# Expert weights in 8192-byte runs, with transposes that read every second column

**Profiler page.** The page is one execution under the profiler, slowest core; times in us unless marked ns, Lnnn a source line. Parts: engine busy times, 40 slices in busy tenths (PEclk is TensorE's granted clock), DMA queues, the critical chain, the costliest instruction groups (busy, mean ns, idle before and its releaser), DMA issues.

```text
span 1165.3 us, 13476 instructions
## 1 busy us (share of the span) xinstructions
PE 1092.0 (94%) x5198; PEld 482.9 (41%) x5198; DVE 264.1 (23%) x567; ACT 156.5 (13%) x262; POOL 11.4 (1%) x26
## 2 busy tenths in 40 slices
PE   5999989999999999999999789999999999999996
PEld 4998663333333333333333453333333333333332
DVE  3665842111111111111111641111111111111114
ACT  4635511000100010001001110000000100010001
POOL 1000000000000000000000000000000000000000
PEclk9999979999999999999999979999999999999998
DMA  9846685999999999999999999999999999999993
GB/s 290 272 135 252 222 337 186 385 409 408 410 410 409 409 410 410 409 410 410 410 409 403 409 353 330 405 409 409 409 409 409 410 410 409 410 410 410 410 410 156
DMA packets 123697, 430.67 MB, mean 370 GB/s; under 512 B 7997, under 2 KB 21613, under 8 KB 123666
## 3 DMA queue, kind: packets, MB, share of 16 engines
q1 hardware_dynamic: 121970, 424.42, 93.2%
q0 software_dynamic: 1696, 5.85, 1.4%
HBM read 429.18 MB, written 1.06 MB: 369 GB/s over the span
## 4 chain that ended last, share of the span: by engine, by line
PE 88%; DVE 7%; ACT 3%; issue 1%; DMA 1%; DVEq 0%; POOL 0%; SPq 0%; POOLq 0%
PE bank L830 57%; PE bank L863 10%; PE bank L812 5%; PE bank L541 4%; PE bank L560 2%; PE bank L562 2%; PE bank L561 2%; DVE xT L1451 2%; ACT arena L939 2%; PE bank L876 1%; PE bank L555 1%; DVE slot_r L1142 1%; DMA ring<-w_in_dram 1%; DVE small L1331 1%; DVE x_sb L1337 1%
## 5 line engine op out<-in xcount | busy, mean ns | idle before, releaser
L830 PE MATMUL bank<-ring,arena 128*64 128x512 f32 x2048 | 446.5, 594 | 2.1 <-DVE arena L1422 2.1
L830 PEld LDWEIGHTS bank<-ring,arena 128*64 128x64 f32 x2048 | 144.2, 137 | 299.5 <-issue 299.5
L830 PE MATMUL bank<-ring,xT 128*64 128x512 f32 x1024 | 226.8, 595 | 0.0
L863 PE MATMUL bank<-xT,arena 128*128 128x512 f32 x256 | 118.4, 605 | 28.7 <-DVE xT L1451 28.7
L1445 DVE TENSOR_TENSOR xT<-xT,bank 128x512 f32<-128x512 f32 x32 | 22.0, 688 | 524.9 <-PE bank L830 524.9
L830 PEld LDWEIGHTS bank<-ring,xT 128*64 128x64 f32 x1024 | 70.7, 137 | 133.3 <-issue 133.3
L863 PEld LDWEIGHTS bank<-xT,arena 128*128 128x128 f32 x256 | 46.0, 189 | 102.8 <-DVE xT L1451 56.9
L939 ACT ACTIVATE arena<-bank 128x512 f32<-128x512 f32 (+1 forms) x67 | 39.8, 594 | 303.0 <-PE bank L812 262.5
L1103 ACT ACTIVATE xT<-bank 128x512 f32<-128x512 f32 x32 | 19.1, 597 | 431.2 <-PE bank L830 431.1
L1451 DVE COPY xT<-bank 128x512 f32<-128x512 f32 x32 | 22.1, 692 | 220.0 <-PE bank L830 220.0
L812 PE MATMUL bank<-x_sb,arena 128*64 128x512 f32 x272 | 64.2, 593 | 0.7 <-DVE arena L1398 0.7
(11 more groups left out here) (187 smaller groups left out, 625.5 us busy)
## 6 DMA issues: line engine op xcount, KB each, us to landing
ring<-w_gate_dram SPq DMA_DIRECT2D x128, 1024.0 KB, 18.2
ring<-w_up_dram SPq DMA_DIRECT2D x128, 1024.0 KB, 18.3
ring<-w_down_dram SPq DMA_DIRECT2D x128, 1024.0 KB, 18.4
ring<-w_in_dram SPq DMA_DIRECT2D x12, 1024.0 KB, 11.0
ring<-w_out_mix_dram SPq DMA_DIRECT2D x4, 1024.0 KB, 4.9
ln_par<-ln_g_dram POOLq DMA_DIRECT2D x4, 512.0 KB, 6.7
ln_par<-ln_b_dram POOLq DMA_DIRECT2D x4, 512.0 KB, 7.6
x_sb<-x_dram SPq DMA_DIRECT2D x2, 512.0 KB, 4.1
```

The costliest lines, as they stand in the source:

```text
L830: last = mm(dst[SLOTS * h:SLOTS * (h + 1), :], lhs[:, k % 4, SLOTS * (k // 4):SLOTS * (k // 4 + 1)], ring[:, slot, D * kk + HALF * h:D * k ...
L863: last = mm(acc[t][h][:, :], scatT[:, t, h, :], y_sb, start=False, stop=True, skip_group_check=True)
```

**Starting point.**

| what | value |
|---|---|
| time, median of 3 runs | 1167.13 us (1165.65 to 1168.86) |
| span of the profiled execution | 1165.3 us |
| TensorE matmuls, busy | 1092.0 us, 94% |
| TensorE weight loads, busy (beside the matmuls) | 482.9 us, 41% |
| VectorE / ScalarE busy | 264.1 us (23%) / 156.5 us (13%) |
| chain that ended last: PE, DVE, ACT, DMA | 88%, 7%, 3%, 1% |
| bytes moved | 430.67 MB in 123697 packets |
| weight loads of an expert matrix, 128 each | 1024 KB, 18.2 to 18.4 us from issue to landing |

**Computes.**

```python
def grouped_moe(x, w_router, router_bias, w_gate, w_up, w_down):
    ...
    for e in range(N_EXPERTS):
        h = jax.nn.silu(xt @ w_gate[e]) * (xt @ w_up[e])
        y = y + gates[:, e:e + 1] * (h @ w_down[e])
    return y.reshape(B, S, D).astype(x.dtype)
```

**Patch.** The rows of a unit are dealt out in pairs: partition p gets rows 2p and 2p + 1 of the unit's 256, one run of 8192 bytes in HBM, instead of rows p and p + 128, two runs of 4096. The contraction index that a streaming matmul sees on partition p is then 2p or 2p + 1, so the transposes of the gathered tokens and of the hidden activations take every second column of a block of 256, instead of 128 neighbouring columns.

```diff
-            weights = [[A[w][layer].rearrange("e (u k p) n -> (e u) p k n", k=2, p=P)
+            weights = [[A[w][layer].rearrange("e (u p k) n -> (e u) p (k n)", k=2, p=P)
                         for w in ("w_gate", "w_up", "w_down")] for layer in range(DEPTH)]
...
-                    sp.dma_start(ring[:, slot, :].rearrange("p (k n) -> p k n", k=2),
-                                 src.rearrange("o p k n -> (o p) k n")).then_inc(landed[slot], 16)
+                    sp.dma_start(ring[:, slot, :], src.rearrange("o p n -> (o p) n")).then_inc(landed[slot], 16)
...
+            def of_pair_rows(src, j):
+
+                return src[:, 2 * P * (j // 2):2 * P * (j // 2 + 1)].rearrange("p (n k) -> p k n", k=2)[:, j % 2, :]
+
...
-                    last = transpose(bank[7][:, P * j:P * (j + 1)], xg[:, P * j:P * (j + 1)])
+                    last = transpose(bank[7][:, P * j:P * (j + 1)], of_pair_rows(xg, j))
...
-                    last = transpose(bank[6][:, P * i:P * (i + 1)], hidden[:, P * i:P * (i + 1)])
+                    last = transpose(bank[6][:, P * i:P * (i + 1)], of_pair_rows(hidden, i))
```

**Effect.** Run time stayed within half a per cent, up by 0.38%.

| | before | changed |
|---|---|---|
| median of 10 runs each | 1167.39 us (1165.65 to 1171.37) | 1171.47 us (1169.54 to 1175.29) |
| ratio, 95% interval | | 1.0038 (1.0024 to 1.0053) |
| span of the profiled execution | 1165.3 us | 1168.3 us |
| median execution, difference | | +4.1 us |
| packets for 430.67 MB | 123697 | 74545 |

The kernel is slower by 0.38%. The times of each kernel lie in two groups (before, nine at 1165.65 to 1168.86 us and one at 1171.37; changed, six at 1169.54 to 1171.99 us and four at 1173.79 to 1175.29), which the two medians mix differently; the lower groups alone have medians of 1167.13 and 1170.46 us, 3.3 us apart. Lines moved by a few numbers: L541 became L540 (transpose), L830 L833 (streaming), L812 L815 (gather), L863 L866 (scatter).

What follows compares the result with a forecast made beforehand. TensorE was taken to bound the expert stage, with no wait on weight loads. Load rate, matmul reads and strided transposes each counted 0 us, sum 0 us: predicted 1167 us, 8 times in 10 between 1162 and 1187 us.

Steps and rivals of the forecast that it cites:

- TensorE sets the time of the expert stage: In the expert stage, one expert takes TensorE 29.0 us, thirty-two 928 us of 1165.3; no wait ends on a weight load.
- The load rate from HBM holds or rises a little: Expert weight loads: half the packets, twice as long, same bytes; rate to hold or rise a little, worth 0 us.
- the head start of the loads: Lead of the expert weight loads in the ring: shrinks by about 27 us over 16 experts, used up at the end.
- The step that failed: Eight of twelve transposes per expert load with a step of 8 bytes; one per 0.14 us, expected unchanged.
- The term of the sum that was set to 0 us: The strided stationary loads of eight transposes per expert, expected to take no longer: 0 us.
- strongest way to the slower side: Strided weight loads of the transposes take twice as long, 8 x 0.14 us in 32 experts: 36 us, kernel 1203 us.

**Why the prediction was right about the loads and wrong about the transposes.**

The main cause of the measured outcome is the four transposes of the gathered tokens. Read with a step of 8 bytes, TensorE's weight load (LDWEIGHTS, the load of the stationary operand, here the input of the transpose) takes 208 ns instead of 140, and in each of 32 experts this puts 0.09 us on TensorE's unbroken chain: the period, from the scatter of one expert to that of the next, went from 29.006 to 29.097 us, 2.9 us in all. With only these transposes strided the period was 29.096 us. With the strided transposes alone, and the old short runs, the kernel took 1171.67 us (1.0037 of before, 1.0021 to 1.0052); with the long runs alone 1167.19 us (0.9993, 0.9975 to 1.0011).

TensorE sets the time of the expert stage, and it waits for no load from HBM: right. The period in the changed kernel is again the sum of TensorE's pieces and the one wait of 0.90 us.

The load rate from HBM holds or rises a little, and a rise buys nothing: right. It rose from 410 to 422 GB/s with runs of 8192 bytes. The last four w_down issues then ran from 1108.85 to 1114.3 us instead of 1120.38 to 1130.9:

```profile
1108.85 5.48 SPq L434 DMA_DIRECT2D ring<-w_down_dram  x4
```

The slowest landing of these was 23.8 us, so all were in by 1138, more than 8 us before the streaming of down began at 1146.59. The time did not follow, neither in the changed kernel nor with the long runs alone.

The estimate that the head start of the loads was just used up at the end (in at 1149.3 us, needed from 1148.9) was wrong by about 2.5 us. The prediction added the time to landing to the end of the last issue, and this time counts from its start. The last issue of the kernel before started at 1128.69 us:

```profile
L434 SPq DMA_DIRECT2D ring<-w_down_dram x1: 2227/2227/2227, 1128.7 to 1128.7; - x1
DMA to landing us min/median/max: 18.1/18.1/18.1
```

So it was in by 1146.8, and the rate of the loads agrees: 90 GB/s from 1145.5 to 1146.0 us, 16 up to 1146.5, 0 after that. The kernel before had about 2.1 us to spare. The conclusion that a higher rate buys nothing does not hang on this. What a lower rate would cost was not measured, as no run lowered it.

The step that failed is "so a slower load would show in full; I expect it unchanged", in both halves. The load did not stay at 140 ns. Nor did a slower load show in full. The row that it used gave the load's duration (138 to 141 ns), and it took this for the pace; the single loads in the trace start 0.11 us apart while each lasts 0.14, so part of a load is hidden behind the work ahead of it. The 68 ns more of a strided load became 10 to 20 ns of pace for a load that follows another, and about 50 ns once per batch, between the first load and the second. That the first costs more because it has no load ahead of it is the reading of these starts; no run tests it by itself. And of the two strided batches (first the hidden activations, then the gathered tokens) the first stands in front of a wait: the second needs ScalarE's copy of the gathered tokens, which ends 0.72 us after the first batch starts, before and after the change alike. With only the hidden activations strided the period was 29.007 us, with only the gathered tokens 29.096 us. The term of the sum that was set to 0 us measured 2.9 us by the periods. The measured 1171.47 us lies inside the stated range of 1162 to 1187 us, but only because the range left room on the slower side; the forecast was of no change.

The prediction's strongest way to the slower side, 36 us from strided loads that take twice as long, named the right cause with a size twelve times too large. It took a doubling of the load for all eight transposes without overlap; the load grew by half, loads overlap, and four of the eight were hidden.

The page SBUF — State Buffer of the Trainium skill, section "Door 1: The DMA port swizzle", says that SBUF has lines of 16 bytes and that float32 can be strided up to 4 elements for free. Here a step of 2 elements made a load of 140 ns last 208, and put 0.10 us on a batch with four such loads; for the weight loads of a transpose in float32 the measurement decides against that rule.

What stays open: the medians differ by 4.1 us, the periods explain 2.9, and the first batch ahead of each layer (0.66 us before, 0.74 now) 0.16 more. The interval of the ratio, 2.8 to 6.2 us, holds 3.1. The strided transposes with short runs had the same surplus (1171.67 us against 1167.33), so it is not from the long runs. Outside the experts the profiled executions differ by more than what is missing, where the work is the same or nearly so: from the last scatter of layer 0 to the first of layer 1 the kernel before took 73.61 us, the changed one 74.56 and the one with the long runs alone 75.30. A part of that is the granted clock: in layer 1's mixer 32 matmuls took 3.97 us before, at a granted clock of 1.00 (2.4 GHz), and 5.64 us in the changed kernel, where it was 0.50 (1.2 GHz) from 655.6 to 657.6 us. Whether the remaining microsecond comes from there, or is real, was not settled.

**What to carry to other kernels.**

Before loads are made more efficient, see whether anything waits for them: here nothing did, and 3% more rate was worth nothing that could be measured (0.9993 of before, 0.9975 to 1.0011), while the price of the new layout was paid on the engine that sets the time. If a permutation has to be absorbed, put it where its engine waits anyway: the batch that stood ahead of a wait took the same slower loads for nothing. Read the pace of a pipelined engine from the starts of neighbouring instructions; the duration of one does not give it. Here 68 ns more per load became 10 to 20 ns for most of them. And when a time to landing is added up, ask from which end of the issue it counts.

**What the runs showed of the hardware.**

- In the experts' transposes, at a granted clock of 1.00, TensorE's weight load of 128 float32 columns took 140 ns (137 to 145) with neighbouring columns and 209 ns (194 to 219) with every second column, in every kernel that had either. Back to back the former start 0.11 us apart and the latter 0.12 to 0.13.
- Other weight loads of 128 neighbouring float32 columns took other times: 190 ns for those of the scatter, and 230 ns (median) for eight transposes of layer 1's mixer in the kernel before, in a stretch with a granted clock of 0.50 (1.2 GHz).
- 1 MiB loads in 128 runs of 8192 bytes ran at 422 GB/s, in 256 runs of 4096 bytes at 410. From 1085 us to the end of the loads, one issue on the sync engine lasted 2.2 us (median) before and 0.33 us after, while the landing took about as long (18.5 and 20.9 us, median): that the sync engine is held up less because there are half as many packets to queue is an inference, not tested.
